# Layer 1's weights rounded to bf16 in DRAM ahead of time, then loaded on SyncE's queue

## The diff under test

Two groups of DRAM buffers in bf16 are added, laid out as the tiles are. In steps 3 to 8 GpSimd issues DMAs from layer 1's f32 weights to these buffers: "kv" and "q" in step 3, "gg" in 5, "ga" in 6, "vg" and "u" in 7, both halves of w_out in 8. Their source rows are 512 f32 (256 for "kv"). SyncE then loads the bf16 buffers to the same places as before: "kv" and "q" in step 7, "gg", "ga" and "vg" in step 8 behind that step's first transposes, "u" at the end of step 8, w_out at the end of step 9. GpSimd also waits for s_ga in every step before 9.

```diff
--- before.py
+++ after.py
@@ -109,6 +109,8 @@
     w_out.append(dram("w_out1", [2, 8, 128, 512], F32, IN).rearrange("h k p n -> h p k n"))
     e_d = dram("econst", [128, 1280], BF16, IN)
     x1_d = dram("x1", [NB * 128, D], F32, "Internal")
+    w1_bf = {k: dram("bf1_" + k, [128, 8, n], BF16, "Internal") for k, (c, n) in SECS.items()}
+    wo1_bf = [dram(f"bf1_out{h}", [128, 8, 512], BF16, "Internal") for h in range(2)]
     out_d = dram("out", [OWN * 128, D], F32, "ExternalOutput")
 
     def sb(name, shape, dt):
@@ -206,6 +208,8 @@
     d_gate0 = [sem(f"d_gate0_{k}") for k in range(2)]
     d_ada1 = [sem(f"d_ada1_{k}") for k in range(4)]
     d_w = {(l, k): sem(f"d_w{l}{k}") for l in range(DEPTH) for k in SECS}
+    d_rw = {k: sem("d_rw" + k) for k in SECS}
+    d_rwo = [sem(f"d_rwo{h}") for h in range(2)]
     d_wo = [[sem(f"d_wo{l}_{h}") for h in range(2)] for l in range(DEPTH)]
 
     s_eps, s_rbh, s_rbl, s_rb = sem("s_eps"), sem("s_rbh"), sem("s_rbl"), sem("s_rb")
@@ -1423,13 +1427,17 @@
                     po.wait_ge(s, v)
             done[signal] += 1
 
-        def load_sec(l, k):
-            nc.gpsimd.dma_start(out=woff[l, k], in_=w_in[l, k]).then_inc(d_w[l, k], 16)
-
-        def load_wout(l, h):
-            if l:
-                po.wait_ge(s_out, 35 + h)
-            nc.gpsimd.dma_start(out=Wout[:, h], in_=w_out[l][h]).then_inc(d_wo[l][h], 16)
+        def load_sec(k):
+            nc.gpsimd.dma_start(out=woff[0, k], in_=w_in[0, k]).then_inc(d_w[0, k], 16)
+
+        def load_wout(h):
+            nc.gpsimd.dma_start(out=Wout[:, h], in_=w_out[0][h]).then_inc(d_wo[0][h], 16)
+
+        def round_sec(k):
+            nc.gpsimd.dma_start(out=w1_bf[k], in_=w_in[1, k]).then_inc(d_rw[k], 16)
+
+        def round_wout(h):
+            nc.gpsimd.dma_start(out=wo1_bf[h], in_=w_out[1][h]).then_inc(d_rwo[h], 16)
 
         def load_x(n):
             for i in range(2):
@@ -1484,32 +1492,19 @@
             for n in kvs:
                 ones(n)
             weight(prev, 1)
+            if g < 9:
+                po.wait_ge(s_ga, 2 * a.g + 2)
             for pc in {2: (0, 1, 2, 3), 4: (4, 5, 6, 7), 5: (8, 9), 6: (10, 11)}.get(g, ()):
-                po.wait_ge(s_ga, 2 * a.g + 2)
                 load_ada1(pc)
-            if g == 7:
-                po.wait_ge(s_ada1, 12)
-                po.wait_ge(s_ga, 2 * a.g + 2)
-                load_sec(1, "kv")
-                load_sec(1, "q")
+            for k in {3: ("kv", "q"), 5: ("gg",), 6: ("ga",), 7: ("vg", "u")}.get(g, ()):
+                round_sec(k)
             if g == 8:
-                po.wait_ge(s_q, 18)
-                load_sec(1, "gg")
-                po.wait_ge(s_gg, 18)
-                load_sec(1, "ga")
-                po.wait_ge(s_ga, 18)
-                load_sec(1, "vg")
-            if g == 9:
-                load_wout(1, 0)
+                round_wout(0)
+                round_wout(1)
             weight(a, 0)
             for n in kvs:
                 copy_k(n, 0)
                 copy_k(n, 1)
-            if g == 8:
-                po.wait_ge(s_vg, 18)
-                load_sec(1, "u")
-            if g == 9:
-                load_wout(1, 1)
 
         def opening():
             p0, p1 = pairs[0:2]
...
@@ -1612,6 +1607,15 @@
             for i in range(n.n):
                 sy.wait_ge(*stored(p.unit, i))
                 load_x(n, i)
+
+        def load_sec(k):
+            sy.wait_ge(d_rw[k], 16)
+            nc.sync.dma_start(out=woff[1, k], in_=w1_bf[k]).then_inc(d_w[1, k], 16)
+
+        def load_wout(h):
+            sy.wait_ge(s_out, 35 + h)
+            sy.wait_ge(d_rwo[h], 16)
+            nc.sync.dma_start(out=Wout[:, h], in_=wo1_bf[h]).then_inc(d_wo[1][h], 16)
 
         def opening():
             p0, p1, p2 = pairs[0:3]
@@ -1647,6 +1651,16 @@
                 load_gate_bias(1)
             if g == 7:
                 turn(units[10])
+                sy.wait_ge(s_ada1, 12)
+                load_sec("kv")
+                load_sec("q")
+            if g == 8:
+                sy.wait_ge(s_q, 18)
+                load_sec("gg")
+                sy.wait_ge(s_gg, 18)
+                load_sec("ga")
+                sy.wait_ge(s_ga, 18)
+                load_sec("vg")
             store(prev, 0)
             q_turn(b, 0)
             y_turn(a, 0, 0)
@@ -1658,6 +1672,12 @@
                 sy.wait_ge(s_ada1, 12)
                 load_x(units[10], 0)
                 load_x(units[10], 1)
+            if g == 8:
+                sy.wait_ge(s_vg, 18)
+                load_sec("u")
+            if g == 9:
+                load_wout(0)
+                load_wout(1)
         store(pairs[-1], 0)
         store(pairs[-1], 1)
         for s in range(4):
```

More of the change, by code:

```diff
@@ L1530, in gpsimd_program @@
             nc.gpsimd.dma_start(out=ada0_st[kc], in_=ada0_d[:, kc]).then_inc(d_ada0[kc], 16)
-        load_sec(0, "kv")
+        load_sec("kv")
         load_x(units[2])
-        load_sec(0, "q")
-        load_sec(0, "ga")
+        load_sec("q")
+        load_sec("ga")
         load_x(units[3])
-        load_sec(0, "gg")
-        load_sec(0, "vg")
+        load_sec("gg")
+        load_sec("vg")
         nc.gpsimd.dma_start(out=WsT[:, 0], in_=wsT_d[0]).then_inc(d_wst[0], 16)
-        load_sec(0, "u")
+        load_sec("u")
         po.wait_ge(s_ada0, 1)
@@ L1542, in gpsimd_program @@
         nc.gpsimd.dma_start(out=spare[:], in_=gate0_d[:, 6:8].rearrange("p k n -> p (k n)")).then_inc(d_gate0[1], 16)
-        load_wout(0, 0)
-        load_wout(0, 1)
+        load_wout(0)
+        load_wout(1)
         load_x(units[4])
```

## The computation

```python
D_MODEL, SEQ, BATCH, DEPTH = 1024, 8192, 2, 2      # 8 query heads, 2 kv heads of 64; window +-128
for l in range(DEPTH):
    ada = cond @ w_ada[l] + b_ada[l]
    shift, scale, gate = jnp.split(ada, 3, axis=-1)
    h = _rms(x) * norm_gain[l]
    h = h * (1.0 + scale[:, None, :]) + shift[:, None, :]
    proj = h @ w_in[l]                              # 1024 x 2816
    q, k, v, g_attn, u, v_gm, g_gm = jnp.split(proj, splits, axis=-1)
    attn = _windowed_gqa(q, k, v, q_gain[l], k_gain[l], sink[l])
    gm = _chunked_gmlp(u, v_gm, w_s[l], b_s[l])
    y = jnp.concatenate([attn * jax.nn.silu(g_attn), gm * jax.nn.silu(g_gm)], axis=-1)
    x = x + gate[:, None, :] * (y @ w_out[l])       # 1024 x 1024
```

## Baseline

| | |
|---|---|
| median of 3 runs | 647.3 us |
| profiled execution, its own time | 648.35 us |
| its span, slowest core | 647.3 us |
| spans of the 8 cores | 629.2 to 647.3 us |
| TensorE busy | 573.2 us, 89% |
| VectorE, ScalarE, GpSimd busy | 371.5, 345.1, 126.1 us |
| SyncE's DMA queue (q1) | 60.49 MB, 44.7% of 16 DMA engines |
| GpSimd's DMA queue (q0) | 31.98 MB, 31.4% |
| HBM read, written | 79.35 MB, 17.83 MB |

### Profiler output for the unedited kernel

The page is one execution under the profiler, slowest core; times in us unless marked ns, Lnnn a source line. Parts: engine busy times, 40 slices in busy tenths (PEclk is TensorE's granted clock), DMA queues, the critical chain, the costliest instruction groups (busy, mean ns, idle before and its releaser), DMA issues.

```text
span 647.3 us, 13724 instructions; the slowest of 8 cores (629.2 to 647.3 us)
## 1 busy us (share of the span) xinstructions
PE 573.2 (89%) x4343; PEld 316.5 (49%) x4343; DVE 371.5 (57%) x799; ACT 345.1 (53%) x698; POOL 126.1 (19%) x162
## 2 busy tenths in 40 slices
PE   0148789999999999999998979699999999999996
PEld 0135454455455555555444535355555555555553
DVE  1226344666575757575567554266675757566656
ACT  2144664364756565555665462365656565656550
POOL 6025020022022212120221413003020212112010
PEclk9999989999899999999999998799999999999999
DMA  8999999279929996958979994967461728181512
GB/s 141 212 200 202 174 167 201 39 187 185 193 68 175 176 175 122 170 103 192 183 195 188 151 183 86 165 154 127 103 175 55 171 59 185 45 155 43 114 42 107
DMA packets 122518, 93.35 MB, mean 144 GB/s; under 512 B 100176, under 2 KB 108752, under 8 KB 121424
## 3 DMA queue, kind: packets, MB, share of 16 engines
q1 hardware_dynamic: 108656, 60.49, 44.7%
q0 software_dynamic: 13792, 31.98, 31.4%
HBM read 79.35 MB, written 17.83 MB: 150 GB/s over the span
## 4 chain that ended last, share of the span: by engine, by line
PE 73%; DMA 12%; DVE 5%; issue 4%; ACT 4%; POOL 1%; SPq 1%; DVEq 0%; ACTq 0%; POOLq 0%
PE ps L451 39%; PE ps L551 16%; PE ps L520 6%; DMA sb_spare<-ada 5%; PE ps L539 3%; PE ps L422 3%; DMA sb_WA<-w_u 3%; PE ps L439 2%; DMA sb_yT<-sb_y 2%; DMA sb_Qz<-sb_qx 2%; PE ps L481 1%; PE ps L477 1%; DVE sb_hT L1038 1%; PE ps L430 1%; ACT sb_PT L852 1%
## 5 line engine op out<-in xcount | busy, mean ns | idle before, releaser
L451 PE MATMUL ps<-sb_WA,sb_hT 128*128 128x512 bf16 x1232 | 292.2, 383 | 8.7 <-DMA sb_WA<-w_u 4.9
L451 PEld LDWEIGHTS ps<-sb_WA,sb_hT 128*128 128x128 bf16 x1232 | 117.9, 98 | 132.5 <-issue 16.8
L852 ACT ACTIVATE sb_PT<-ps 128x512 bf16<-128x512 f32 x204 | 117.9, 595 | 55.9 <-PE ps L520 53.3
L551 PE MATMUL ps<-sb_Wout,sb_yT 128*128 128x512 bf16 x544 | 129.0, 381 | 4.5 <-DMA sb_yT<-sb_y 2.5
L1477 POOL TENSOR_TENSOR sb_wgt<-sb_sg,sb_rinv 128x512 f32<-128x512 bf16 x34 | 36.1, 1061 | 398.6 <-DVE sb_rinv L1152 398.6
L520 PE MATMUL ps<-sb_Qz,sb_Kz 128*128 128x256 bf16 x408 | 75.9, 275 | 13.4 <-ACT sb_PT L852 8.1
L551 PEld LDWEIGHTS ps<-sb_Wout,sb_yT 128*128 128x128 bf16 x544 | 52.0, 98 | 59.8 <-issue 7.7
L1174 DVE TENSOR_TENSOR ps<-ps,sb_gate_bc 128x512 f32<-128x512 f32 x68 | 47.3, 695 | 49.6 <-PE ps L551 49.6
L1462 POOL COPY sb_Kz<-sb_Kn 64x1536 bf16<-64x1536 bf16 (+1 forms) x40 | 55.9, 1397 | 26.7 <-DVE sb_Kn L1052 22.7
L520 PEld LDWEIGHTS ps<-sb_Qz,sb_Kz 128*128 128x128 bf16 x408 | 34.3, 98 | 39.4 <-issue 15.5
L1177 DVE TENSOR_TENSOR sb_xres<-ps,sb_xres 128x512 f32<-128x512 f32 x68 | 47.1, 692 | 7.1
(11 more groups left out here) (117 smaller groups left out, 577.7 us busy)
## 6 DMA issues: line engine op xcount, KB each, us to landing
x<-sb_xres SPq DMA_DIRECT2D x18, 512.0 KB, 5.8
sb_xres<-x SPq DMA_DIRECT2D x17, 512.0 KB, 5.1
out<-sb_xres SPq DMA_DIRECT2D x16, 512.0 KB, 3.0
sb_WB<-ada POOLq DMA_DIRECT2D x12, 512.0 KB, 11.0
sb_xres<-xin SPq DMA_DIRECT2D x12, 512.0 KB, 6.6
sb_Wout<-w_out POOLq DMA_DIRECT2D x4, 1024.0 KB, 38.8
sb_xres<-xin POOLq DMA_DIRECT2D x6, 512.0 KB, 51.1
sb_Wout<-ada POOLq DMA_DIRECT2D x4, 512.0 KB, 26.7
```

What stands on the lines that cost most here:

```text
L451: m = nc.tensor.matmul(o[:], lhsT=H[:, kc, i * 128:(i + 1) * 128], rhs=W[:, kc, :], start=(kc == 0), stop=(kc == 7))
L551: m = nc.tensor.matmul(o[:], lhsT=yT[i][:, c, :], rhs=Wout[:, hf, c, :], start=(c == 4), stop=(c == 3))
L852: nc.scalar.activation(out=PT[kv * 3 + r][:], in_=ps[3 + t % 2][:], func=AF.Exp).then_inc(s_pt, 1)
```

## Forecast, written ahead of the run

The prediction took TensorE as the limit almost everywhere, except at the handover in steps 8 and 9, where it waits for transfers. Its sum was 647.3 - 18.0 + 6.5 = about 636 us, range 625 to 652.

## Measured

Slower: a run takes 1.3% more time than it did.

| | before | after |
|---|---|---|
| median of 10 runs | 647.58 us | 653.88 us |
| ratio after to before, 95% interval | | 1.0126 [1.0097, 1.0155] |
| profiled execution, its own time | 648.35 us | 650.1 us |
| spans of the 8 cores | 629.2 to 647.3 us | 639.3 to 649.0 us |
| median of the 8 spans | 638.8 us | 644.9 us |

The kernel became 1.3% slower, where 636 us had been forecast. The profiled execution is the fastest of the ten, so its slowest core understates the loss. The median of the 8 spans shows it: 6.1 us more.

What follows compares the result with a forecast made beforehand.

Steps and rivals of the forecast that it cites:

- 18.0 us are at stake: Handover in steps 8 and 9: 12.6 us of TensorE waits plus 5.4 us of lost clock could be recovered.
- 1 MB of bf16 lands in 8 to 10 us: Layer 1's weight loads on SyncE's queue: 1 MB needs about 8 to 10 us in place of w_u's 16.6 us.
- the wait for u goes: Handover: w_u lands before it is wanted, ending TensorE's 4.9 us wait for it.
- step 9's Qz transpose no longer meets a w_out load: Handover: w_out's load is issued behind the Qz transpose; TensorE had waited 5.2 us for Qz.
- step 10 queues behind 2 MB of w_out: Step 10: transposes queue behind w_out's 2 MB, a new cost within the estimated 6 to 7 us.
- w_out comes late: w_out is issued later, close to its first use, a new cost within the estimated 6 to 7 us.
- The step that failed: Steps 3 to 8: TensorE bears about 2 MB of extra writing per step, as a full step at DMA share 1.01 suggests.
- all new costs: Extra writing in steps 3 to 8, step 10's queueing, later w_out, w_out's rounding in step 8: 6 to 7 us.
- the premise: Steps 3 to 8: a step 31.78 of 32 us busy at DMA share 1.01 suggests TensorE bears the extra writing.
- The rival that the prediction named: Steps 3 to 8: slow short-row rounding delays transposes some 3 us beyond slack, weights late, about 662 us; over 2% slower: 0.15.
- The gain: Handover in steps 8 and 9: the 18.0 us of waits and lost clock, subtracted in full from 647.3 us.

## Looking back

### Why the prediction was wrong

The prediction said 636 us, range 625 to 652; the kernel takes 653.9 us against 647.6, 1.3% slower.

The main cause: a rounding DMA (f32 weights read from DRAM, bf16 written back to DRAM on GpSimd's queue) that is still in flight when the transposes of its step are issued slows them, and TensorE waits. In step 7 GpSimd's last DMA landed at 331.6 us in place of 324.3, in step 8 w_out's rounding took 28.0 us, and the Qz transposes beside them landed after 13.8 and 15.6 us, where one with nothing beside it takes 3.2. Without the rounding of vg and u the kernel took 646.0 us, without that of w_out 645.6 us; in both runs SyncE loaded other rounded weights in their place, so that its queue carried the same bytes in the same order. Each is worth about 8 us. The new wait of GpSimd for s_ga stood in both runs, so it is not the cause. The median core's steps 7, 8, 9 and 10 went from 33.1, 37.2, 38.2 and 32.1 us to 42.7, 41.3, 31.8 and 33.0.

Point by point:

- That 18.0 us are at stake where layer 0 hands over to layer 1 (12.6 us of waits and 5.4 us of lost clock, read on the slowest core) held for that core. With all rounding moved out of steps 7 and 8 (to steps 3 to 6), steps 7 to 10 took 132.4 us on core 5 in place of 149.8, 17.4 less. On the median core it was 11.1 us.
- That 1 MB of bf16 lands in 8 to 10 us, so that the wait for u goes, held for u: 5.9 us, and no wait. The loads that ran beside a rounding or beside each other took 7.1 to 15.4 us. That step 9's Qz transpose no longer meets a w_out load held too: it landed after 3.2 us in place of 12.1, step 9 fell to 31.8 us, and the stretch of 388 to 420 us ran at full clock.
- That step 10 queues behind 2 MB of w_out and w_out comes late was true and small: 0.9 us on the median core.
- The step that failed is a cost: that a step which keeps TensorE busy for 31.78 of 32 us at a DMA share of 1.01 shows it to bear about 2 MB more of writing per step, the rounding, so that all new costs, w_out's rounding in step 8 among them, come to 6 to 7 us. The mean share of a 32 us window says nothing on when in the step the DMAs are in flight. The amount was also misread: the rounding is 1.5, 0, 1 and 1 MB in steps 3 to 6, and 2 MB only in steps 7 and 8. In steps 3 to 6 the premise held (134 us together in both kernels, on the median core). In step 7 2 MB of rounding took the place of 1.5 MB of casting loads, beside two extra hT transposes, which took 12.15 us to issue in place of 8.23 (and 2.97 without the rounding), and beside the new loads of kv and q; in step 8 the rounding ran beside 3 MB of loads. Measured on the median core, steps 7, 8 and 10 cost 14.6 us more (9.6 + 4.1 + 0.9).
- The rival that the prediction named (the rounding delays the transposes of steps 3 to 8 by some 3 us each, which gives 662 us) had the right kind of mechanism and the wrong spread: two steps with 9.6 and 4.1 us, not six with 3.
- The gain was read on one core. Before the change core 5 had 46.2 us in step 9, the median core 38.2, the best 32.9; the change takes its price from every core and pays the full gain only to those that had lost most in step 9. The cores' spans drew together, from 629.2 to 647.3 us to 639.3 to 649.0.

Was it the queue's order? Moving the loads of kv and q behind step 7's transposes shortened that step by 6.2 us and lengthened the next by 5.0 (663.5 us in all), because a yT transpose of step 8 then stood behind them and TensorE waited 4.1 and 5.6 us for it on two cores. With every bf16 load on GpSimd's queue step 7 still took 43.0 us. Without the rounding, the same loads ahead of the Qz transpose cost nothing in step 7. There the order matters only under the rounding. The Trainium skill states in "DMA: Bandwidth & Descriptors", section "Issuing engines are not separate DMA queues", that DMAs of all engines run on the same 16 DMA engines and interleave. The traces agree: with no weights on its queue the Qz transpose still took 8.64 us to issue and 13.3 us to land.

Was it the amount or the place? The amount in all was the same in the next two runs, and their times differ, so it is not that. Rounding vg in step 3 and u in step 4 freed step 7 (33.1 us) but cost 10.5 us in step 3, where 2.5 MB landed 34.0 us after issue and the Qz transpose was due after 15. With the 1.5 MB of the change the last rounding of step 3 landed after 20.6 us on core 5, at no cost to TensorE, and after 24.6 us on core 1, which lost 3 us. With all of it in steps 3 to 6 these grew by 29.2 us and the kernel took 666.4 us; the 2 MB that steps 5 and 6 then held cost 5.7 and 7.6 us there. What counts in every step is how far the rounding reaches past the Qz transpose, and the more a step holds, the further it reaches.

Was it the short rows? Not for the time of the kernel: with rows of 16 KB read and 8 KB written in place of 2 and 1 KB it took 684.8 us. The cores came apart. On the eight cores of the change as it is, the rounding of u landed 19.7 to 24.3 us after its issue and step 7 took 40.6 to 44.0 us, nearly in that order. With long rows it landed after 15.3 and 17.2 us on two cores, and their step 7 took 36.3 and 37.9 us: a rounding that ends sooner does cost less. On a third it landed after 53.5 us and step 7 took 81.2 us; there 96 packets carried 2.10 MB on GpSimd's queue, and three yT transposes landed after 33.3 us at the median. The Trainium skill, "DMA: Bandwidth & Descriptors", section "Queues, rings and completion order", states that a DMA engine takes turns between its queues by packets. No run here settles whether that is what happened: on the two quick cores, beside 96 and 112 packets of some 22 KB on GpSimd's queue from 300 to 348 us, the yT transposes landed after 6.0 and 6.8 us at the median.

Still open: why long rows slow some cores and not others, and whether HBM or the DMA engines themselves are what the rounding and the transposes share. Neither was tried.

### What to carry to other kernels

Moving a slow transfer off a critical stretch helps only if it finds a real gap: lay its issue and landing times beside the issue times of the small transfers that an engine waits for (here the transposes) in that very step. A window's mean DMA share does not show a gap of 15 us. A DRAM-to-DRAM conversion does not replace the slow transfer; it keeps it and adds a second one, so each must be placed. Where the slowest of several cores sets the time, read a term's gain on the median core too: a cost laid on all cores against a gain on some of them turns a saving into a loss.

### What the runs showed of the hardware

- With 7.9 MB of casting loads into the core's own memory replaced by rounding from DRAM to DRAM, GpSimd's queue took the same share of the DMA engines: 31.6% against 31.4%, for the same 31.98 MB. The extra 7.9 MB of SyncE's queue, in bf16, raised its share from 44.7 to 44.9% only.
- A Qz transpose landed after 3.2 us with nothing beside it, after 9.1 to 12.5 us beside the casting loads of steps 8 and 9 before the change, after 5.7 to 10.1 us near the end of the rounding of step 3 on the 8 cores of the changed kernel, and after 13.8 and 15.6 us beside the roundings of its steps 7 and 8.
- Longer rows spread the landing of one rounding over 15.3 to 53.5 us among the cores of one execution, where it was 19.7 to 24.3 us with short rows, and made the kernel slower (684.8 us).
- The waits cost clock as well. On core 5, in the two stretches from 324 to 388 us the granted clock fell to 0.84 and 0.89, a mean of the two levels 2.4 and 1.2 GHz. In the stretch from 388 to 420 us, where TensorE no longer paused, it was 1.00, where it had been 0.79.
